# mLSTM rows transposed by DMA, hT stored by token tile, and the next sequence's normalisation and the weight queue re-placed

## What was changed

- `hT` is stored by token tile, `[128, NT, KC, 128]`. The DMA transposes that fill it take one tile of 128 tokens with all 2048 columns each, and are issued in `outputs` of head 3, one per chunk, behind the transpose of that chunk's row tile; before, they were issued in `project`. The multiplication by the norm's weights stays in `project`.
- The finished row `ob` goes to `mixT` by DMA transpose on SyncE's queue. TensorE's transposes and ScalarE's copies are gone; the norm's weights lie along the row (`gmb`, loaded for each head), and GpSimd multiplies the z half of `soz` by them.
- Normalisation of the next sequence: two buffers `xnm`, the first load issued during attention (step 200), tiles spread 5, 6, 5 over heads 0 to 2, and scaling placed behind the second value eviction of four, no longer ahead of the first.
- The loads and saves of weights during attention are issued by ScalarE in place of SyncE, some one step earlier.
- Waits at the start of `outputs` name an earlier value eviction (`a_v`), and the backward state `Ub` lies elsewhere in the arena.

```diff
@@ -110,7 +110,7 @@
         def sem(name):
             return es.enter_context(nc.semaphore(name))
-        hT = sb("hT", [128, KC, SEQ], BF16)
+        hT = sb("hT", [128, NT, KC, 128], BF16)
         mixT = sb("mixT", [128, KC, SEQ], BF16)
         WR = [sb("WR%d" % i, [128, KC, 512], BF16) for i in range(2)]
...
@@ -162,7 +161,7 @@
         PA = PP[2].bitcast(BF16).rearrange("p (k e) -> p k e", k=KC)
         xf = [carve('mx', 49152 + 8192 * i, [128, D], F32) for i in range(2)]
-        xnm = carve('ar', 26624, [128, D], BF16)
+        xnm = [carve('ar', 23552 + 4096 * i, [128, D], BF16) for i in range(2)]
         qT = [carve('mx', 32768 + 8192 * i, [128, 2, SEQ], BF16) for i in range(2)]
...
         ob = [carve('ar', 23552 + 512 * i, [128, 256], BF16) for i in range(2)]
         soz = [carve('ar', 24576 + 2048 * i, [128, 512], F32) for i in range(2)]
+        gmb = carve('ar', 30720, [128, 256], F32)
         hA = [carve('ar', 28672 + 1024 * i, [128, 256], F32) for i in range(2)]
         Uf = carve('ar', 39936, [128, 257], F32)
-        Ub = carve('ar', 24576, [128, 257], F32)
+        Ub = carve('ar', 22016, [128, 257], F32)
...
@@ -378,10 +382,9 @@
         def pre(s, h, tb, place):
             if s + 1 >= nseq or h == 3:
                 return None
-            order = [(3, 1)] if h == 0 else []
-            for k in (2, 1, 0) if h == 0 else (3, 2, 1, 0):
-                order += [(k, 0), (k, 1)] if k == 2 or (h == 0 and k == 1) else [(k, 0)]
-            return (0, 6, 11)[h] + order.index((tb, place)) if (tb, place) in order else None
+            order = ([(3, 0), (2, 0), (2, 1), (1, 0), (0, 0)], [(3, 0), (2, 0), (2, 1), (1, 0), (1, 1), (0, 0)],
+                     [(3, 0), (3, 1), (2, 0), (1, 0), (0, 0)])[h]
+            return (0, 5, 11)[h] + order.index((tb, place)) if (tb, place) in order else None
         def vp(s, T):
...
                         for j in range(4):
-                            m = pe.matmul(pg[32 * j:32 * j + 32, :], Wg[:, kc, :], hT[:, kc, 512 * j:512 * j + 512],
+                            m = pe.matmul(pg[32 * j:32 * j + 32, :], Wg[:, kc, :], hT[:, 4 * j:4 * j + 4, kc, :],
                                           start=(kc == 0), stop=(kc == KC - 1), tile_position=(0, 32 * j))
                     if i == 7:
...
             def state_b(s, h, c):
-                if c < NT - 1:
+                if c < NT - 1 or h > 0:
                     pe.wait_ge(d_ub, vst(s, h, c + 1))
-                elif h > 0:
-                    pe.wait_ge(a_mx, vh(s, h - 1, 15))
                 else:
                     pe.wait_ge(d_n5, vb(s, 31))
                     pe.wait_ge(g_one, s + 1)
                 pe.wait_ge(a_v, vh(s, h, 15 - c))
                 pe.wait_ge(d_kx, vh(s, h, 15 - c))
                 pe.matmul(bank(5)[:, 0:257], kxb[c % 4], vext[:, c, :], start=True, stop=True).then_inc(p_st, 1)
-
-            def out_transpose(s, h, c):
-                i = c % 2
-                pe.wait_ge(d_ob, vh(s, h, c))
-                if c > 0:
-                    pe.wait_ge(a_mx, vh(s, h, c - 1))
-                else:
-                    pe.wait_ge(d_ub, vst(s, h, 1))
-                for k in range(2):
-                    m = pe.transpose(bankb(5)[:, csl(k)], ob[i][:, csl(k)], identb)
-                m.then_inc(p_ot, 1)
...
                         for kc in range(KC):
-                            m = pe.matmul(bank(b), W[:, kc, csl(which)], hT[:, kc, 512 * tb:512 * tb + 512], start=(kc == 0), stop=(kc == KC - 1))
+                            m = pe.matmul(bank(b), W[:, kc, csl(which)], hT[:, 4 * tb:4 * tb + 4, kc, :], start=(kc == 0), stop=(kc == KC - 1))
                         m.then_inc(p_qk, 1)
-                        if tb == 3 and h > 0:
-                            out_transpose(s, h - 1, 14 + which)
                     for c in range(4 * tb + 3, 4 * tb - 1, -1):
                         i = 15 - c
...
                         pe.wait_ge(d_sz, vh(s, h, c - 2))
+                    elif c == 1:
+                        pe.wait_ge(a_v, vh(s, h, 13))
+                        pe.wait_ge(d_pm, vh(s, h, 0))
                     else:
-                        pe.wait_ge(a_v, vh(s, h, 15))
-                        pe.wait_ge(d_pm, vh(s, h, 0))
+                        pe.wait_ge(a_v, vh(s, h, 12))
                     for kc in range(KC):
-                        m = pe.matmul(bank(b), hT[:, kc, csl(c)], W[:, kc, :], start=(kc == 0), stop=(kc == KC - 1))
+                        m = pe.matmul(bank(b), hT[:, c, kc, :], W[:, kc, :], start=(kc == 0), stop=(kc == KC - 1))
                         if c == 0 and kc == 3:
                             state_b(s, h, 1)
                         if c == 0 and kc == 7:
                             front(s, h, 1)
-                        if c >= 2 and kc == 3:
-                            out_transpose(s, h, c - 2)
                     m.then_inc(p_oz, 1)
                     if c == 0:
...
                     if nb == 0:
-                        pe.wait_ge(a_mx, vh(s, 3, T))
+                        pe.wait_ge(ld_ob[T % 2], vob(s, 3, T))
                     if k >= 4:
                         pe.wait_ge(d_y, 64 * s + k - 3)
...
-                    if k < 2:
-                        out_transpose(s, 3, 14 + k)
             for s in range(nseq):
...
                 else:
-                    act.wait_ge(ld_xf[b], 16 * (8 * (s - 1) + T // 2 + 1))
-                    if T > 0:
-                        act.wait_ge(st_xn, 16 * (16 * (s - 1) + T))
-                    else:
+                    act.wait_ge(ld_xf[1 - b], 16 * (8 * (s - 1) + T // 2 + 1))
+                    if T > 1:
+                        act.wait_ge(st_xn[1 - b], 16 * (8 * (s - 1) + T // 2))
+                    elif T == 0:
                         act.wait_ge(ld_mx[0], 128 * s)
                         act.wait_ge(ld_mx[1], 128 * s)
-                        act.wait_ge(p_pv, vt(s - 1, 255))
+                        act.wait_ge(p_pv, vt(s - 1, 251))
+                    else:
+                        act.wait_ge(ld_mx[3], 128 * s)
                 if vp(s, T) > 2:
                     act.wait_ge(d_rl, vp(s, T) - 2)
...
+            def load(nm, s):
+                act.dma_start(out=wslot(nm, s), in_=wd[nm]).then_inc(w_[nm], 16)
+
+            def save(nm):
+                if nseq > 1:
+                    act.wait_ge(wp_[nm], 16)
+                    act.dma_start(out=wd[nm], in_=wslot(nm, 0)).then_inc(w_[nm], 16)
+
+            def weights(s, t):
+                if s > 0:
+                    if t == 12:
+                        act.wait_ge(p_q, vq(s, 0, 15))
+                        load('AB2', s)
+                    elif t == 47:
+                        act.wait_ge(p_q, vq(s, 1, 15))
+                        load('Z1', s)
...
+                        load('QKV0', s)
+                elif t in (3, 16, 24, 42, 72, 84, 135, 150, 215):
+                    save(('AB0', 'A1', 'Z0', 'AB2', 'Z1', 'Z2', 'A3', 'Z3', 'QKV0')[(3, 16, 24, 42, 72, 84, 135, 150, 215).index(t)])
+
             def attention(s):
                 lf, tA = gt["lf"].rearrange("p t c -> p (t c)"), gt["tA"].rearrange("p t c -> p (t c)")
...
+                    x_square(s + 1, T, xf[1 - T % 2], xnm[1 - T % 2])
             def pre_scale(s, h, tb, place):
                 T = pre(s, h, tb, place)
                 if T is not None:
-                    x_scale(s + 1, T, xf[T % 2], xnm)
+                    x_scale(s + 1, T, xf[1 - T % 2], xnm[1 - T % 2])
             def states(s, h):
+                if h > 0:
+                    for i in range(2):
+                        act.wait_ge(ld_ob[i], vob(s, h - 1, 14 + i))
                 for tb in (3, 2, 1, 0):
                     pre_square(s, h, tb, 0)
                     act.wait_ge(p_qk, 32 * s + 8 * h + 2 * (3 - tb) + 1)
                     act.activation(qTm[:, 512 * tb:512 * tb + 512], bank(1), AF.Copy, scale=128.0 ** -0.5).then_inc(a_mq, 1)
-                    pre_scale(s, h, tb, 0)
                     for c in range(4 * tb + 3, 4 * tb - 1, -1):
                         i = 15 - c
                         b = (6, 7, 2, 3)[i % 4]
                         act.wait_ge(p_v, vh(s, h, i))
                         act.copy(vext[:, c, 0:256], bank(b)[:, 0:256]).then_inc(a_v, 1)
                         if i % 4 == 1:
+                            pre_scale(s, h, tb, 0)
                             pre_square(s, h, tb, 1)
                         if i % 4 == 3:
                             pre_scale(s, h, tb, 1)
             def outputs(s, h):
                 if s + 1 < nseq and h < 3:
-                    act.wait_ge(st_xn, 16 * (16 * s + (6, 11, 16)[h]))
+                    for i in range(2):
+                        act.wait_ge(st_xn[i], 16 * (8 * s + ((2, 3), (5, 6), (8, 8))[h][i]))
                 act.wait_ge(ld_mx[3], 128 * (s + 1))
-                for c in range(NT + 2):
+                for c in range(NT + 1):
                     if 1 <= c <= NT:
```

(118 more changed lines are left out.)

39 lines of the change are left out of this document (6 added, 33 removed).

## The computation

```python
h = rmsnorm(x, norm_g)
proj = h @ w_in            # [2048, 6672]: aq ak av az | mq mk mv mo mz gates
# group A: 8 query heads, 2 kv heads of 128; q, k RMS-normalised, 2-D rotary
attn_out = blocked_gqa_attention(aq, ak, av) * silu(az)
# group B: 4 mLSTM heads (qk 128, v 256), chunks of 128, one scan per direction
hm = h_fwd + h_bwd
hm = sigmoid(mo) * hm
hm = rmsnorm(hm, mlstm_norm_g)          # per head of 256
mlstm_out = hm * silu(mz)
y = x + concatenate([attn_out, mlstm_out]) @ w_out
```

## Baseline

| what | before |
|---|---|
| time, median of 3 runs (lowest, highest) | 3988.75 us (3981.07, 3994.11) |
| profiled execution: its own time, span of the slowest core | 3992.16 us, 3991.1 us |
| spans of the 8 cores, granted clock | 3952.6 to 3991.1 us, 0.983 to 0.993 |
| busy: PE, DVE, ACT, POOL | 3784.0 us (95%), 1590.8 us (40%), 1627.8 us (41%), 836.9 us (21%) |
| mLSTM heads 0 to 3 of sequence 0 | 146.9, 133.1, 133.3, 126.3 us |
| mLSTM heads 0 to 3 of sequence 1 | 131.9, 134.5, 133.6, 125.8 us |
| each mLSTM head of sequence 2 | 126 us |
| `outputs` of head 3 (16 chunks) | 67.6 us in sequences 0 and 1, 67.7 us in sequence 2 |
| `project` of sequences 0, 1 and 2 | 242.3, 242.7, 224.7 us |
| TensorE's waits: ahead of L598 for DVE L1220; ahead of L692 for ACT L857 | 7.4 us in 12; 6.9 us in 12 |

### Profiler output for the unedited kernel

One profiled execution on the slowest core, in us unless ns is written; L12 is line 12 of the kernel. 1 busy time (PEld: TensorE's weight loads), 2 busy tenths in 40 slices (PEclk: granted clock), 3 DMA queues, 4 the chain that ended last, 5 costly groups with the idle time before them and its releaser, 6 DMA issues.

```text
span 3991.1 us, 84876 instructions; the slowest of 8 cores (3952.6 to 3991.1 us)
## 1 busy us (share of the span) xinstructions
PE 3784.0 (95%) x27094; PEld 2347.1 (59%) x27094; DVE 1590.8 (40%) x4765; ACT 1627.8 (41%) x3571; POOL 836.9 (21%) x1211
## 2 busy tenths in 40 slices
PE   5879998999999999999999999999999999999999
PEld 3555776555554447677655555444767765665544
DVE  5523332544552253333254455225333325444511
ACT  4455675444330016566643433001656653223300
POOL 4513410211110053332011111005333201111100
PEclk9989999999999999999999999999999999999999
DMA  9475423353219933121223211994212210010276
GB/s 229 84 119 96 82 65 102 108 164 101 65 70 202 212 112 83 33 56 52 86 86 120 80 43 42 192 218 123 74 42 55 54 32 32 34 44 22 83 194 146
DMA packets 305390, 382.61 MB, mean 96 GB/s; under 512 B 187072, under 2 KB 236736, under 8 KB 290368
## 3 DMA queue, kind: packets, MB, share of 16 engines
q1 hardware_dynamic: 288752, 341.47, 33.1%
q0 software_dynamic: 16208, 35.72, 6.2%
HBM read 278.06 MB, written 102.76 MB: 95 GB/s over the span
## 4 chain that ended last, share of the span: by engine, by line
PE 76%; SPq 10%; DMA 5%; issue 4%; DVE 3%; ACT 2%; POOL 1%; DVEq 0%; ACTq 0%; POOLq 0%
PE PP L692 15%; PE PP L420 10%; PE PP L719 8%; PE PP L637 8%; PE PP L430 8%; PE PP L510 8%; PE PP L492 7%; PE PP L617 7%; SPq L1592 5%; DMA arena<-c_rope 2%; DMA arena<-x 1%; SPq L1566 1%; PE PP L672 1%; SPq L1431 1%; SPq L1598 1%
## 5 line engine op out<-in xcount | busy, mean ns | idle before, releaser
L816 ACT ACTIVATE arena<-PP 128x1024 bf16<-128x1024 f32 x768 | 771.1, 1025 | 187.6 <-PE PP L492 184.0
L692 PE MATMUL PP<-WR,hT 128*128 128x512 bf16 x3072 | 716.9, 379 | 6.9 <-ACT arena L857 6.9
L719 PE MATMUL PP<-WR,mixT 128*128 128x512 bf16 x3072 | 677.6, 383 | 26.9 <-DVE arena L1230 26.8
L420 PE MATMUL PP<-WR,hT 128*128 128x512 bf16 (+1 forms) x3072 | 561.1, 326 | 5.2 <-DVE arena L1230 2.2
L719 PEld LDWEIGHTS PP<-WR,mixT 128*128 128x128 bf16 x3072 | 301.9, 99 | 399.7 <-issue 49.4
L492 PE MATMUL PP<-mixT 128*128 128x512 bf16 x1536 | 458.0, 380 | 17.0 <-ACT arena L816 12.5
L692 PEld LDWEIGHTS PP<-WR,hT 128*128 128x128 bf16 x3072 | 292.3, 98 | 287.8 <-issue 9.2
L420 PEld LDWEIGHTS PP<-WR,hT 128*128 128x128 bf16 x3072 | 299.0, 98 | 233.7 <-issue 8.3
L430 PE MATMUL PP<-WR,hT 128*128 128x256 bf16 x3072 | 399.3, 274 | 21.2 <-ACT arena L777 9.7
L775 ACT ACTIVATE mixT<-PP 128x128 bf16<-128x128 f32 x480 | 127.3, 274 | 686.4 <-DVE arena L930 680.3
L430 PEld LDWEIGHTS PP<-WR,hT 128*128 128x128 bf16 x3072 | 299.9, 98 | 136.6 <-issue 28.5
(11 more groups left out here) (150 smaller groups left out, 3904.9 us busy)
## 6 DMA issues: line engine op xcount, KB each, us to landing
arena<-x SPq DMA_DIRECT2D x192, 256.0 KB, 6.7
y<-arena SPq DMA_DIRECT2D x192, 256.0 KB, 5.2
mixT<-x SPq DMA_DIRECT2D x38, 1024.0 KB, 7.0
arena<-c_rope SPq DMA_DIRECT2D x192, 128.0 KB, 2.2
WR<-wd_OUT SPq DMA_DIRECT2D x12, 2048.0 KB, 9.8
xnd<-arena SPq DMA_DIRECT2D x32, 512.0 KB, 3.0
WR<-wd_QKV SPq DMA_DIRECT2D x8, 2048.0 KB, 7.9
WR<-wd_OZ SPq DMA_DIRECT2D x8, 2048.0 KB, 7.9
```

Of the source, the lines that this page charges most:

```text
L420: m = pe.matmul(bank(b)[:, 0:ncol], hT[:, kc, csl(T)], W[:, kc, 0:ncol], start=(kc == 0), stop=(kc == KC - 1))
L692: m = pe.matmul(bank(b), hT[:, kc, csl(c)], W[:, kc, :], start=(kc == 0), stop=(kc == KC - 1))
L719: m = pe.matmul(bank(k % 4), mixT[:, kc, csl(T)], W[:, kc, :], start=(kc == 0), stop=(kc == KC - 1))
L816: act.activation(PT[t % NPT], spair[t % 2][:, 0:1024], AF.Exp, scale=128.0 ** -0.5).then_inc(a_ex, 1)
```

## On the chip

Change in run time: +0.86%.

| | before | after |
|---|---|---|
| time, median of 5 runs each | 3982.20 us | 4023.98 us |
| ratio of the undisturbed runs | | 1.0086, 95% interval 1.0057 to 1.0114 |
| span of the slowest core in the profile | 3991.1 us | 4011.1 us |
| median span of the cores of each die | 3970.4, 3968.8 us | 3990.8, 3991.8 us |
| busy: PE, ACT, POOL | 3784.0, 1627.8, 836.9 us | 3769.6, 1532.0, 976.0 us |

The change makes the kernel slower by 0.9 per cent, some 34 us of 3982, with less work on TensorE and ScalarE. The ratio compares undisturbed executions alone; one of the five after (4648.72 us) ran with one die at a lower granted clock, the other four took 4012.12 to 4025.20 us.

The account below looks back on a forecast made before the run. TensorE was taken to bound the kernel almost everywhere. From 3989 us, gains of 107 us and losses of 54 us (27 us for each of two sequences) gave about 3935 us, range 3880 to 4005 us.

Parts of the forecast that it names:

- the added GpSimd product has room: Outputs: GpSimd's extra multiplication by the norm's weights fits in its spare time; no cost was put on it.
- 5.8 us a chunk: Outputs of head 3: time SyncE needs per chunk in series for the hT and row transposes, against a 4.2 us chunk.
- each such stage would grow by 16 us: Outputs of head 3 with hT transposes, two sequences: the stage runs at SyncE's queue pace, about 16 us longer.
- the 0.6 expected: Outputs: a 64 KB row transpose keeps SyncE's queue perhaps 0.6 us, against 1.2 us for one of 128 KB.
- the seam: From head 3's outputs to the projection: 3 us, plus 8 us until first residual tiles arrive behind the queue, per sequence.
- the prediction had 28: mLSTM output chunks: removing TensorE's transposes gives 20 us over 192 chunks, and the waits beside them perhaps 8 us more.
- the prediction gave back 45: Six heads of sequences 0 and 1 that normalise the next sequence: 45 us of their 57 us excess comes back.
- the net gain of 12 us forecast there: Projections of sequences 0 and 1: 34 us gained without hT transposes, less 3 and 8 us per sequence at the seam.
- the longer outputs of head 3: Head 3's outputs in two sequences: about 16 us longer each, because SyncE's transpose queue sets the pace.
- an hT queue at 7.6 us: Strongest way to slower: transposes cost 7.6 us or more, head 3's outputs and seam grow 60 to 70 us; about 4010 us.

## Review

### Why the prediction was wrong

**The main cause, which the prediction did not have.** The change makes the kernel slower because of the load that brings the norm's weights as a row, one per head. In 11 of the 12 heads SyncE issues it behind a 2 MB load or save of weights; it lands 8.4 us later in the median, up to 14.1 us. GpSimd waits for it before its first copy of the forward state, and TensorE's second numerator needs that copy: 72.7 us of TensorE's waits in 12 passes, and after each the first 16 products run for a while at the lower clock (5.1 us in place of 3.45 us in a head of sequence 2). With the load and its waits taken out, and the multiplication kept, the ratio to before went from 1.0086 to 0.9897, about 75 us. The kernel before with nothing but such a load and its waits added was 1.0166 times as long, about 66 us.

**The step that failed.** The prediction disposed of the norm's weights in one sentence: the added GpSimd product has room. The product does: 0.7 us in a chunk of 4.06 us, and the heads were at their shortest (123.3 us) with it running. But an operation's price is also that of its operand. The diff showed a load issued behind the weights and a wait placed ahead of the state copies; the load was not followed to its landing, and the price put on it was nothing. The profile before had the price of what stands ahead of it: a 2 MB load of QKV weights landed after 7.9 us in the median.

**The second missing term.** A row leaves its buffer by DMA, so at the end of a head ScalarE has to wait for a landing where before it waited for a TensorE transpose. 2.3 us was the usual landing, but at the ends of three heads of sequence 0 it took 14 to 15 us, because GpSimd's fp32 load of the next OZ weights was issued 0.8 us ahead of the row. Issuing that load after the rows had landed took off 0.67 per cent (27 us) in one pair of kernels and 22.5 us in another. The prediction priced the row transposes by the time that they hold the queue, and not by a landing beside other traffic.

**The hT transposes in head 3's outputs: the forecast mechanism did not occur.** The prediction said that a transpose keeps the queue 5.1 us or more, that with the row transpose this is 5.8 us a chunk, and that each such stage would grow by 16 us. (By its own figures, 5.8 us against a chunk of 4.2, 16 chunks would have grown by 26 us; the 16 us are not what its pace gives.) The transposes did not lengthen it at all: with the weight row and the delayed rows out of the way the 16 chunks took 65.2 us with the transposes (sequence 1) and 65.2 us without (sequence 2), and 67.0 us before. What did lengthen the stage in the changed kernel, to between 71.6 and 79.0 us, is the wait for the weight row in its first chunk. The prediction's 5.1 to 7.6 us were readings from under the projection, beside residual loads and stores of the output. In the outputs the median was 2.8 us; put back under the projection, in the new layout, it was 7.2 us. So the number belonged to the place and not to the operation. The row transpose was mis-sized the other way, 1.16 us for the 0.6 expected: half the bytes of the 128 KB transpose (1.2 us) cost the queue as much. The sum, 4.0 us, just fits the chunk. What was forecast rightly is the seam: residual tiles come late, 12.1 and 10.5 us of TensorE's wait in sequences 0 and 1, where the prediction had 11 us each. That the size fits is in part luck, since it was to come from a queue far behind its chunks; with the weight row and the delayed rows gone the same waits were 8.0 and 7.7 us. Apart from the seam the projections came to 224.7 and 225.0 us, which is the 224.7 us that the prediction took for one without hT transposes under it. The prediction overlooked that the last row transpose also delays the residual tiles a little in sequence 2 (229.0 against 224.7 us). Putting the hT transposes back under the projection, in the kernel with the wait moved, changed nothing (ratio 0.9973 against 0.9975): what the seam costs, the projection saves.

**The gains: one about right, one too large.** In the kernel without the weight row and its waits, and with the OZ load issued after the last rows (ratio 0.9840), they can be read stage by stage. Without TensorE's transposes, and with the earlier waits at the start of `outputs`, a head of sequence 2 takes 123.3 us where it took 126.0, 2.7 us times 12 heads, 32 us; the prediction had 28. Of the excess of the six heads that normalise, 57 us, the prediction gave back 45. Measured were some 26: all 22 us of sequence 1 (its heads 0 to 2 take 123.2 us each, where they took 132 to 135 us), but only 4 of the 35 us of sequence 0, where heads 1 and 2 still took 132.5 and 142.7 us. The projections of sequences 0 and 1, some 242 us before, take 236.8 and 235.5 us in the changed kernel; the net gain of 12 us forecast there was measured, but the projection of sequence 2 gave 4 us of it back. These are the slowest cores. Others had less to gain: in the kernel before, the projections of sequences 0 and 1 took 224 to 249 us from core to core. Attention and the projection pass ahead of it became 5 us shorter in each of sequences 1 and 2 of the changed kernel, which nothing in the prediction held. There TensorE's waits ahead of a product of the z gates for ScalarE (3.2 us) and for its weights (1.4 to 1.6 us) are gone; whether the weight loads by ScalarE or the new order of its work did that was not tried and stays open. In sequence 0 it was 9 us between the slowest cores and 4 us between the medians of the eight.

**The sum.** Forecast were 54 us faster; measured were about 34 us slower. The weight row (75 us) and the delayed rows (23 to 27 us) are about 100 us that had no term; with them the forecast would have been some 46 us slower, near the 34 us measured. Without these two the kernel was about 64 us faster than before (41 to 87 us by the interval). In that run's profile the span was 86 us under that of the kernel before: 33 us in the heads of sequence 1, 10 us in those of sequence 2, 15 us in those of sequence 0, 15 us in the three projections together, and the rest ahead of the heads. The heads of sequence 0 still took 524.8 us, where four of 123.3 us would be 493 us. These 32 us are as much as the prediction had set for the longer outputs of head 3, which did not occur. So that the rest of the forecast comes near the 64 us is in part luck: one error covers another. The range reached 4005 us on the slow side, but for the wrong reason, an hT queue at 7.6 us.

### What to carry to other kernels

When a change gives an operation a new operand, follow that operand's load to its landing, with what is issued ahead of it on its queue and beside it on others, and place the wait at the first instruction that reads it and not at the top of the engine's pass: an in-order engine that waits early also holds back the copies on which the bottleneck depends. A DMA's price read in one stage is the price beside that stage's traffic; before it is carried to another stage, look at the DMA share of both (here 1.04 and 0.18 before the change). With a buffer that is emptied by DMA, other traffic can become a wait at the end of a loop, so issue a large load after the small transfers that somebody waits for: here that gave 23 to 27 us.

### What the runs showed of the hardware

- The same DMA transpose of a 128 x 2048 bf16 tile from DRAM kept SyncE's queue 2.8 us in the median in a stage with a DMA share of 0.67, and 7.2 us under the projection, and landed 5.5 and 10.3 us after its issue.
- A transpose of 64 KB between places on chip kept the queue 1.16 us in the median, one of 128 KB 1.2 us. The one of 64 KB landed in 2.3 us in the median of 192, and in 14.3 to 15.3 us where an fp32 weight load on GpSimd's queue was issued 0.8 us ahead of it.
- A broadcast load of 128 KB landed 3.9 us after its issue with no weights ahead of it, and 7.7 to 8.4 us behind a 2 MB load where little else ran (sequence 2). Behind a 2 MB save it took 12.1 us in one place, and 21.8 us in the same place when GpSimd's fp32 load of 2 MB (as bf16) was issued 0.7 us after it.
- After TensorE's wait of some 4 us in sequence 2 the granted clock of the following 6.6 us was 0.74; after one of 12 us in sequence 0 the following 7 us had 0.60.
